# Narrow expert blocks: rows turned by transposes and their two lots summed on ScalarE and VectorE

**Profiler page.** The page is one execution under the profiler, slowest core; times in us unless marked ns, Lnnn a source line. Parts: engine busy times, 40 slices in busy tenths (PEclk is TensorE's granted clock), DMA queues, the critical chain, the costliest instruction groups (busy, mean ns, idle before and its releaser), DMA issues.

```text
span 1678.3 us, 23091 instructions
## 1 busy us (share of the span) xinstructions
PE 1629.9 (97%) x8301; PEld 1367.7 (81%) x8301; DVE 1319.9 (79%) x1133; ACT 1101.5 (66%) x1076; POOL 225.5 (13%) x398
## 2 busy tenths in 40 slices
PE   7999999999999999998999999999999999999996
PEld 6988788888879887887888788888788887888875
DVE  5667756545466677568998999989999899998997
ACT  4355644443443556547778887778887688877885
POOL 0034440000000344406930000000000000000000
PEclk9999999999999999998999999999999999999998
DMA  8744454555545444545998999999999999999894
GB/s 312 270 173 169 167 176 153 211 198 177 199 152 177 174 160 172 184 151 227 390 402 333 412 421 400 407 340 391 421 408 410 347 369 424 420 401 386 349 411 204
DMA packets 71782, 488.58 MB, mean 291 GB/s; under 512 B 8651, under 2 KB 11932, under 8 KB 13212
## 3 DMA queue, kind: packets, MB, share of 16 engines
q1 hardware_dynamic: 69052, 483.89, 74.4%
q10 hardware_dynamic: 2656, 3.70, 0.6%
HBM read 484.94 MB, written 2.62 MB: 291 GB/s over the span
## 4 chain that ended last, share of the span: by engine, by line
PE 72%; DVE 12%; issue 5%; DMA 4%; POOL 4%; ACT 3%; DVEq 0%; ACTq 0%; SPq 0%; POOLq 0%
PE bank L418 18%; PE bank L420 18%; PE bank L419 18%; DVE w_lo L414 4%; DMA w_raw<-expert_slabs 3%; PE bank L1931 3%; PE bank L1932 3%; PE bank L1719 2%; PE bank L1722 2%; PE bank L1721 2%; DVE e_v L411 2%; DVE e_uy L414 2%; PE bank L1910 2%; PE bank L1948 1%; POOL head_nw L612 1%
## 5 line engine op out<-in xcount | busy, mean ns | idle before, releaser
L414 DVE TENSOR_TENSOR w_lo<-w_raw,w_hi 128x2048 fp32r<-128x2048 f32 x288 | 654.5, 2292 | 216.8 <-ACT w_hi L405 216.2
L405 ACT ACTIVATE w_hi<-w_raw 128x2048 fp32r<-128x2048 f32 x288 | 551.3, 1918 | 397.1 <-PE bank L420 287.8
L418 PE MATMUL bank<-w_hi,hT 128*128 128x512 f32 x720 | 286.2, 398 | 4.9 <-DVE w_lo L414 2.2
L420 PE MATMUL bank<-w_hi,hT 128*128 128x512 f32 x720 | 281.7, 391 | 0.0
L419 PE MATMUL bank<-w_lo,hT 128*128 128x512 f32 x720 | 281.5, 391 | 0.0
L418 PEld LDWEIGHTS bank<-w_hi,hT 128*128 128x128 f32 x720 | 136.0, 189 | 32.4 <-issue 2.5
L420 PEld LDWEIGHTS bank<-w_hi,hT 128*128 128x128 f32 x720 | 135.8, 189 | 29.0
L419 PEld LDWEIGHTS bank<-w_lo,hT 128*128 128x128 f32 x720 | 136.2, 189 | 26.8
L414 DVE TENSOR_TENSOR e_uy<-w_raw,e_k 128x2048 fp32r<-128x2048 f32 x56 | 128.9, 2302 | 17.2 <-ACT e_k L405 17.2
L411 DVE TENSOR_TENSOR e_v<-w_raw,hT 128x2048 fp32r<-128x2048 f32 x55 | 126.0, 2290 | 10.3 <-ACT hT L402 10.1
L405 ACT ACTIVATE e_k<-w_raw 128x2048 fp32r<-128x2048 f32 x56 | 107.5, 1920 | 33.9 <-PE bank L420 23.4
(11 more groups left out here) (351 smaller groups left out, 3108.1 us busy)
## 6 DMA issues: line engine op xcount, KB each, us to landing
w_raw<-expert_slabs SPq DMA_DIRECT2D x334, 1024.0 KB, 7.6
w_raw<-mix_slabs SPq DMA_DIRECT2D x88, 1024.0 KB, 4.8
w_raw<-dense_slabs SPq DMA_DIRECT2D x33, 1024.0 KB, 4.8
bias_lines<-bias ACTq DMA_DIRECT2D x1, 1536.0 KB, 6.0
X<-in_x SPq DMA_DIRECT2D x2, 512.0 KB, 6.0
bias<-bias_lines SPq DMA_DIRECT2D x1, 1024.0 KB, 6.8
yT<-in_ffn_norm_g ACTq DMA_DIRECT2D x2, 512.0 KB, 5.6
v_buf<-expert_slabs SPq DMA_DIRECT2D x1, 1024.0 KB, 4.8
```

The lines of the kernel that those rows point to most:

```text
L405: act.activation(hi_slot(n), raw_of(n, early), ACT.Copy).then_inc(hi_ready, 1)
L414: eng.tensor_tensor(lo_slot(n), raw_of(n, early), hi_slot(n), ALU.subtract).then_inc(lo_ready, 1)
L418: pe.matmul(dst, hi, whi, start=first, stop=False, skip_group_check=True)
L420: return pe.matmul(dst, lo, whi, start=False, stop=last, skip_group_check=True)
```

**Old kernel.**

- time of the profiled execution, us: 1680.13
- span, us: 1678.3
- granted TensorE clock over the span: 0.991
- TensorE matmul busy, us (share): 1629.9 (97%)
- VectorE busy, us (share): 1319.9 (79%)
- ScalarE busy, us (share): 1101.5 (66%)
- DMA, whole span: 291 GB/s
- records of the fold matmul (L1948): 448, from 905.4 to 1654.7 us

**Reference program.**

```python
SEQ, D_MODEL, N_EXPERTS, TOP_K, FF_EXPERT = 256, 1024, 8, 2, 3584

def swiglu(h, w_gu, w_down):
    gu = h @ w_gu
    g, u = jnp.split(gu, 2, axis=-1)
    return (jax.nn.silu(g) * u) @ w_down

def moe_swiglu(h, router_w, w_gu, w_down):
    ...
    for e in range(N_EXPERTS):
        out = out + cw[:, e:e + 1] * swiglu(xf, w_gu[e], w_down[e])
```

**Patch.** In narrow blocks the eight fold matmuls of a step become eight 128x128 transposes into two PSUM banks, 2 and 3. ScalarE copies the second lot of turned rows of each bank to SBUF, VectorE adds the first lot; Silu then works in SBUF, and the product reads SBUF alone. Bank 3 was one of three that took the scattered sums; they now use banks 6 and 7 twice, and the spread of the next picks comes one step later. The order on ScalarE and VectorE is moved to fit. `fold` goes.

```diff
                 def fold_turn(b, m):
-                    for i, raw in enumerate((gate_raw, up_raw)):
+                    for bk, raw in ((2, gate_raw), (3, up_raw)):
                         for j in range(4):
-                            at = SEQ * i + NARROW * j
-                            ins = pe.matmul(bank[2][:, at:at + NARROW], raw[:, P * j:P * j + P], fold[:, :],
-                                            start=True, stop=True, skip_group_check=True)
+                            ins = pe.transpose(bank[bk][:, P * j:P * j + P], raw[:, P * j:P * j + P], ident[:, :])
                     ins.then_inc(e_turn, 1)
...
+        def two_rows(bk):
+            return bank[bk][:, :].rearrange("p (j h s) -> p j h s", h=2, s=NARROW)
...
-                def fold_silu(b, m):
+                def fold_low(b, m):
                     act.wait_ge(e_turn, MSTEPS * b + m + 1)
-                    act.activation(silu_T, bank[2][:, 0:SEQ], ACT.Silu).then_inc(f_silu, 1)
+                    for dst, bk in ((silu_T, 2), (prod_T, 3)):
+                        act.activation(dst.rearrange("p (j s) -> p j s", s=NARROW), two_rows(bk)[:, :, 1, :],
+                                       ACT.Copy).then_inc(f_low, 1)
+
+                def fold_silu(i2, m):
+                    act.wait_ge(f_gate, MSTEPS * i2 + m + 1)
+                    act.activation(silu_T, silu_T, ACT.Silu).then_inc(f_silu, 1)
...
-                def fold_prod(b, i2, m):
+                def fold_sums(i2, m):
+
+                    for i, (dst, bk, done) in enumerate(((silu_T, 2, f_gate), (prod_T, 3, f_up))):
+                        both = dst.rearrange("p (j s) -> p j s", s=NARROW)
+                        dve.wait_ge(f_low, 2 * (MSTEPS * i2 + m) + i + 1)
+                        dve.tensor_tensor(both, two_rows(bk)[:, :, 0, :], both, ALU.add).then_inc(done, 1)
+
+                def fold_prod(i2, m):
+                    dve.wait_ge(f_up, MSTEPS * i2 + m + 1)
                     dve.wait_ge(f_silu, MSTEPS * i2 + m + 1)
-                    dve.tensor_tensor(prod_T, bank[2][:, SEQ:2 * SEQ], silu_T, ALU.mult).then_inc(f_prod, 1)
+                    dve.tensor_tensor(prod_T, prod_T, silu_T, ALU.mult).then_inc(f_prod, 1)
...
                 def narrow_block(b, i2, closing=False):
                     hi(c, 17, 18, 19, 20, 21)
-                    fold_silu(b, 2)
+                    fold_low(b, 2)
                     take_gate(b, 3, used + 16)
+                    fold_silu(i2, 2)
                     hi(c, 22)
+                    take_up(used + 18)
                     fold_hi(i2, 2, 0)
-                    take_up(used + 18)
                     hi(c, 23, 24, 25, 26)
...
                 def narrow_block(b, i2, closing=False):
-                    lo(c, 5, 6, 7, 8, 9)
-                    fold_prod(b, i2, 0)
-                    for i in range(3):
-                        add_scattered(b, i)
+                    lo(c, 5, 6, 7, 8)
+                    fold_sums(i2, 0)
+                    for i in range(2):
+                        add_scattered(b, i, True)
+                    lo(c, 9)
+                    fold_prod(i2, 0)
+                    lo(c, 10)
+                    for i in range(2, 4):
+                        add_scattered(b, i, True)
                     fold_lo(b, 0, 0)
...
-                    lo(c, 15, 16, 17, 18, 19)
-                    fold_prod(b, i2, 2)
+                    lo(c, 16, 17, 18, 19)
+                    fold_sums(i2, 2)
                     lo(c, 20)
+                    fold_prod(i2, 2)
+                    lo(c, 21)
                     fold_lo(b, 2, 0)
...
-                def scatter(b, i):
+                def scatter(b, i, two=False):
                     t, hf = i // 2, i % 2
-                    bk = (6, 7, 3, 6)[i]
-                    if i == 3:
+                    bk = ((6, 7, 6, 7) if two else (6, 7, 3, 6))[i]
+                    if two and i >= 2:
+                        pe.wait_ge(x_add, 4 * b + i - 1)
+                    elif i == 3:
                         pe.wait_ge(x_add, 4 * b + 1)
...
-                        for i in range(3):
-                            scatter(b, i)
+                        for i in range(2 if two else 3):
+                            scatter(b, i, two)
                     up(MOE0 + 6, c, 1, two)
                     if not opening:
-                        scatter(b, 3)
-                    spread(b, opening)
+                        for i in range(2 if two else 3, 4):
+                            scatter(b, i, two)
+                    if not two:
+                        spread(b, opening)
...
                         turned(b, m - 1)
+                        if first and two:
+                            spread(b, opening, two)
```

More of the change, by code:

```diff
@@ L277, in build @@
         silu_T, prod_T = rows[:, 0:SEQ], rows[:, SEQ:2 * SEQ]
-        upper, iota_x, fold = wgt[:, 0:P], wgt[:, P:2 * P], wgt[:, 2 * P:2 * P + NARROW]
+        upper, iota_x = wgt[:, 0:P], wgt[:, P:2 * P]
         col_no = squares[:, :, :].rearrange("p t e -> p (t e)")[:, 0:COLS * 2 * EXPERTS].rearrange(
@@ L337, in build @@
         gather_ps, xg_act, xg_dve, xg_both = sem("gather_ps"), sem("xg_act"), sem("xg_dve"), sem("xg_both")
-        f_silu, f_prod = sem("f_silu"), sem("f_prod")
-        col_ready, iota_ready, fold_ready = sem("col_ready"), sem("iota_ready"), sem("fold_ready")
+        f_low, f_gate, f_up, f_silu, f_prod = sem("f_low"), sem("f_gate"), sem("f_up"), sem("f_silu"), sem("f_prod")
+        col_ready, iota_ready = sem("col_ready"), sem("iota_ready")
         early_raw = {MOE0 + 3: v_buf[:, :], MOE0 + 4: bias_flat[:, 0:HALF]}
@@ L1012, in narrow_block @@
                     hi(c, 9, 10)
-                    fold_silu(b, 0)
+                    fold_low(b, 0)
                     take_gate(b, 1, used + 6)
                     hi(c, 11)
-                    fold_hi(i2, 0, 0)
+                    fold_silu(i2, 0)
                     hi(c, 12)
                     take_up(used + 8)
-                    hi(c, 13)
+                    fold_hi(i2, 0, 0)
+                    hi(c, 13, 14, 15)
+                    fold_low(b, 1)
+                    take_gate(b, 2, used + 10)
                     spread_out(b)
-                    hi(c, 14, 15)
-                    fold_silu(b, 1)
-                    take_gate(b, 2, used + 10)
+                    fold_silu(i2, 1)
                     hi(c, 16)
@@ L1027, in narrow_block @@
                     hi(c, 17, 18, 19, 20, 21)
-                    fold_silu(b, 2)
+                    fold_low(b, 2)
                     take_gate(b, 3, used + 16)
+                    fold_silu(i2, 2)
                     hi(c, 22)
+                    take_up(used + 18)
                     fold_hi(i2, 2, 0)
-                    take_up(used + 18)
                     hi(c, 23, 24, 25, 26)
-                    fold_silu(b, 3)
+                    fold_low(b, 3)
                     take_gate(b, 4, used + 22)
                     hi(c, 27)
+                    fold_silu(i2, 3)
+                    take_up(used + 24)
+                    hi(c, 28)
                     fold_hi(i2, 3, 1)
-                    take_up(used + 24)
-                    hi(c, 28, 29, 30, 31)
-                    fold_silu(b, 4)
+                    hi(c, 29, 30, 31)
+                    fold_low(b, 4)
                     take_gate(b, 5, used + 28)
                     hi(c, 32)
-                    fold_hi(i2, 4, 0)
+                    fold_silu(i2, 4)
                     hi(c, 33)
                     take_up(used + 30)
+                    fold_hi(i2, 4, 0)
                     hi(c, 34, 35, 36, 37)
-                    fold_silu(b, 5)
+                    fold_low(b, 5)
                     take_gate(b, 6, used + 34)
                     hi(c, 38)
+                    fold_silu(i2, 5)
+                    take_up(used + 36)
+                    hi(c, 39)
                     fold_hi(i2, 5, 1)
-                    take_up(used + 36)
-                    hi(c, 39, 40)
-                    fold_silu(b, 6)
+                    hi(c, 40)
+                    fold_low(b, 6)
                     hi(c, 41)
+                    fold_silu(i2, 6)
                     if closing:
@@ L1420, in route @@
                 chain(dve.memset(seats[:, 2 * TT:2 * TT + 1, 0:1], 0.0))
-                dve.tensor_tensor(fold[:, :], ident[:, 0:NARROW], ident[:, NARROW:P], ALU.add).then_inc(fold_ready, 1)
             def experts():
@@ L1457, in take_y, with add_scattered @@
                                                  op0=ALU.mult, op1=ALU.subtract).then_inc(y_lo_ready, 1)
-                def add_scattered(b, i):
+                def add_scattered(b, i, two=False):
                     t, hf = i // 2, i % 2
@@ L1462, in add_scattered @@
                     dve.tensor_tensor(X[:, t, CHUNK * hf:CHUNK * (hf + 1)], X[:, t, CHUNK * hf:CHUNK * (hf + 1)],
```

(51 more changed lines are left out.)

**Forecast.** The prediction took VectorE and the DMA queues to be at their limit beside TensorE in narrow blocks, TensorE alone in wide ones. Four blocks at +4.5 - 2.5 us, about +8 on 1681.65, gave 1690 us, range 1674 to 1704.

**Outcome.** Change in run time: +1.4%.

The kernel after takes 1705.86 us (median of 4 runs, 1703.22 to 1707.12) against 1681.6 us before: ratio 1.0143, 95% interval 1.013 to 1.0156, 24 us slower. The prediction was 1690 us with a range of 1674 to 1704.

A forecast was written before the change was run, and what follows sets the result against it.

The forecast's parts named there:

- VectorE's sums lengthen each narrow block by about 4.5 us: Narrow blocks: two added sums per turn give VectorE 5.9 us a block against 1.6 spare; about 4.5 us lengthens each.
- TensorE's saving lands by 2.5 us a block: Narrow blocks: transposes save TensorE 0.85 us a turn; about 3 turns a block count, 2.5 us, or 10 over four.
- ScalarE's added time lengthens the block little: Narrow blocks: two copies per turn add 5.2 us to ScalarE, lengthening them little, though the hand-over grows by a round trip.
- The wide blocks keep their time: Wide blocks, where TensorE is busy throughout: they were to keep their TensorE time, with no cost added.
- Four narrow blocks alike: All four narrow blocks were each given the same +4.5 - 2.5 us, about +8 us together.
- The two-bank scatters move waits and cost nothing: Scattered sums in two banks: the claim was that they move waits and remove none; no time was given to them.
- net of 2 us per narrow block: Each narrow block: +4.5 us for VectorE's sums less 2.5 us of TensorE's saving; about +8 us over four.

**Why the direction was right and the size was not.**

The change costs 24 us for two reasons of about the same size: the time of the two sums per turn on a VectorE that was already full in the narrow blocks (88.39 of 90 us; about 12.6 us), and the longer chain of hand-overs between ScalarE and VectorE, with the new order of their queues and the fixed cost of four more instructions per turn (about 13 us). The transposes give back 2.7 us. By ratios on 1681.5 us, where each of the last three rows is uncertain by some 3 us:

| part | from to | us |
|---|---|---|
| two-bank scatters alone | 1 to 1.0001 | 0 |
| transposes and the two banks, no copies or sums | 1 to 0.9984 | -2.7 |
| copies and sums of 4 columns each, with their waits and the new order of the queues | 0.9984 to 1.0063 | +13.3 |
| the other columns of the copies | 1.0063 to 1.0068 | +0.8 |
| the other columns of the sums | 1.0068 to 1.0143 | +12.6 |

Point by point:

- *VectorE's sums lengthen each narrow block by about 4.5 us, 18 us in all.* The mechanism was right, the size too large. With the sums cut to 4 of 256 columns the kernel took 1694.41 us and not 1705.86; with two such sums added to the kernel before, 1693.01 us and not 1681.4. Either way it is about 12 us, 3 per block; the cut sums still took 7.4 us of VectorE's time where the full ones took 20.9, and what that costs stands in the term of the chain. VectorE got 17.3 us more busy time in the run with the two sums added, a third of which fell into time in which it had been idle.
- *TensorE's saving lands by 2.5 us a block, 10 us in all, for the turns on TensorE's part of the chain.* This step failed. With the transposes and neither copies nor sums the kernel took 0.9984 of the time before (0.9974 to 0.9994): 2.7 us of the 10, although TensorE was busy 15.9 us less. That a piece of work lies on the chain did not make its time removable: VectorE and the DMA were as full beside it (88.39 of 90 us and 0.98 in the first narrow block), and TensorE, which had stood for 48.4 us of the span, stood for 62.8, with longer waits for VectorE's low parts of the weights.
- *ScalarE's added time lengthens the block little, though the hand-over is longer by a round trip.* The first half holds: two more copies per narrow turn, added to the kernel before, cost 3.4 us, and cutting the copies to 4 columns took off 0.8 us, no more than the scatter of the runs. The second half was named and priced at nothing, without a row for it. This step failed, and it is the largest term that was missing. With copies and sums of 4 columns, so nearly without their work, the kernel still took 1.0063 of the time before, 13 us more than without these steps. VectorE's busy time there is 4.7 us above the run without them (1324.1 against 1319.4), which at the 0.68 us per us of the run with two added sums would be about 3 us, an estimate; the other 10 us are what is left, and are put down to waits. The trace of the changed kernel shows such waits: after a sum or a Silu the next step stands behind a split of 2.28 us in VectorE's queue, and ScalarE waits in its own queue for 31 us in all, with the high parts of weights behind it. Each turn then ends later, and the next transposes wait for its low part, which the kernel before did not do.
- *The wide blocks keep their time.* They did not: 120.55 us became 121.69, 3.4 us over three. The wide block's first matmul now waits for the last low part of its gathered tokens, 1.4 us over three; in VectorE's queue that part stood behind the split of half 41, and the edit puts it behind that of half 42. With the added sums alone the wide blocks stayed at 120.55 us; with copies and sums of 4 columns they took 121.17. So most of this belongs to the chain and its order, not to the work of the sums.
- *Four narrow blocks alike.* The first three grew by 11.9 us together, the last, with the end, by 11.1. No gather covers its last turn, which takes 8.37 us to the low part where it took 5.60; 2.28 us of that is one split of weights that the new order puts ahead of the low part. TensorE idles 3.70 us, and then runs at half its clock for 5 us.
- *The two-bank scatters move waits and cost nothing.* So it is: alone they gave 1681.72 us, ratio 1.0001.

The forecast's net of 2 us per narrow block came from a sum with a loss too large, a gain too large, and one loss left out. The first two errors nearly cancel: 12.6 less 2.7 is 9.9 us, near the 8 that were forecast, and that is luck. The loss left out, about 13 us, decided the size; by the measured size of the other two terms the time would have been inside the range.

Open: how much of the 13 us is the number of hand-overs and how much the new places of the steps in the two queues. Both changed together: in each of the seven turns of a block the low part also comes one split of the weights later in VectorE's queue than before. No run has the new steps with the old number of splits ahead of the low part. In the last block the trace shows the order at work, with 2.28 of 2.77 us; what it costs in the other turns is not shown. On such waits the Trainium skill, "Perfetto Trace Analysis", section "Optimizing Scalar/DVE Operations", says that where Scalar or Vector are not saturated but cause bubbles on other engines, breaking up instructions may complete work sooner. In the first narrow block ScalarE (79.71 of 90 us) may fit that condition, VectorE (88.39) hardly does; no run here shows whether splits of half the length would help.

**What to carry to other kernels.**

Before trading matmul time for elementwise steps, look at the stretch where the steps go: where VectorE and the DMA were as full as TensorE here, most of the saved TensorE work became waiting (15.9 us less busy, 2.7 us less time). Count hand-overs between two queues as a cost of their own, together with their places in the order: each stood behind whatever long instruction the other queue had ahead of it, here 2.28 us, even when its own work was nearly nothing. When steps are added, check in the order of each queue whether the result that others wait for has slipped behind one more long instruction. Look at the last pass of a loop by itself, since the work that hides a longer chain in the others is missing there.

**What the runs showed of the hardware.**

A sum of 128x4 took 158 ns on VectorE, in the run with the sums cut to 4 columns. In the kernel after, one of 128x256 took 415 ns:

```profile
L1496 DVE TENSOR_TENSOR rows<-bank,rows 128x256 f32<-128x256 f32 x56 | 20.9, 415 | 8.0 <-ACT rows L956 8.0
```

With a 64th of the columns 38% of the time stays, so small steps on a full engine are dear. The Trainium skill, "VectorE: DVE Perf Modes", section "The TRN2 errata", gives (N+151)/0.96 ns for an fp32 tensor_tensor of N columns: as an estimate, 161.5 and 424 ns for 4 and 256. The trace agrees within some 2%: 158 and 415 ns.

TensorE's clock fell after its idle time in the last block. Three windows of the kernel after, then one of the kernel before (length; busy PE, PEld, DVE, ACT, POOL; clock; DMA; GB/s):

```profile
1679.40:1683.10 3.70, 0.00 (x1) 0.01 (x1) 3.09 (x4) 0.66 (x2) 0.00 (x0) 0.78 0.00 0
1683.10:1688.10 5.00, 5.00 (x12) 3.93 (x13) 0.00 (x0) 0.00 (x0) 0.00 (x0) 0.50 0.00 0
1688.10:1689.50 1.40, 1.33 (x6) 0.75 (x4) 0.00 (x0) 0.00 (x0) 0.00 (x0) 0.94 0.00 0
```

```profile
1653.10:1663.20 10.10, 9.90 (x49) 7.45 (x47) 7.82 (x6) 4.44 (x4) 0.00 (x0) 1.00 0.10 41
```

After 3.70 us without a matmul the granted clock was 0.50, which is 1.2 GHz of 2.4, for 5 us: 12 matmuls started 0.43 us apart where they are 0.23 us apart at the full clock, so about 2.4 us (12 times 0.20, an estimate) of the last block's 11.1 are the clock and not the wait itself. In the kernel before, the same matmuls ran at 1.00.
